# Second layer's feed-forward tokens: GpSimd writes them in bf16 and DMAs turn them, in place of TensorE transposes; first layer norm moved behind the mixer's own work

## Chip, cores, metric

One Trainium2 chip, all 8 cores. Each core runs the same program on its own sequence of the prompt (2048 tokens) and its own 16 sample sequences of 8 tokens (one tile of 128 tokens); no core waits for another. The metric is the device time of the slowest core in microseconds (us).

## What is computed

Two layers. Each has a mixer (a gated linear recurrence beside a short gated convolution), a residual and a layer norm, then a squared-ReLU feed-forward part, a residual and a second layer norm.

```python
proj = x @ w_in                                   # q f i g B C h, 512 columns each
o, s_new = _hgrn2(silu(q), log_f, k, i_val, s_hgrn)   # recurrence over tokens, state 4 x 128 x 128
o = rms_norm(o) * onorm_g * silu(g)
yc = gate_b * conv3(gate_c * h)
x = _layer_norm(ALPHA * x + concat(o, yc) @ w_out, ln1_g, ln1_b)
hid = square(relu(x @ w_ff1))                     # 1024 -> 4096
x = _layer_norm(ALPHA * x + hid @ w_ff2, ln2_g, ln2_b)
```

## The kernel before

**Tiles.** Tokens lie in 17 tiles of 128: tiles 0 to 15 are the prompt, tile 16 is the sample tile. `R` (128 x 17 x 1024, f32) holds all of them in SBUF, tokens on partitions. Matmuls need tokens with the model dimension on partitions, so each layer also needs them turned.

**The mixer.** The loop `super_(l, s)` handles two prompt tiles (i = 2s and i1 = 2s + 1) in each of 8 stages s = 0 to 7. In the second layer (l = 1) the sample tile follows, in `sample(l)`. A stage on TensorE is `project` (L555) for the blocks zf, zq, zg, zc, zh, zb, the output projection of the two tiles of the stage before (`out_projection`, L633), `values` (L564), key transposes, scores, chunk states, outputs, and `mean_square` (L619), which needs `OSQ` from ScalarE. ScalarE computes exponentials and logs, VectorE the scans, products and convolution taps (`conv_taps`, L1399, L1403, L1410; `conv_inputs`, L1376, L1380, L1386), GpSimd `centre` (L1654), `state_end` (L1660) and `scaled_gates` (L1667).

**Turned tokens of the mixer, layer 2.** `token_copy(l, i)` on ScalarE (L899) writes tile i of `R` in bf16 to `XBn` (tile 1 to `XBm`), and a DMA transpose on SP (L1854) writes it to `XTc`. There is one `XBn`, so `token_copy(l, i)` waits until the transposes of tiles up to i - 1 have landed (`xtc_ld`). The next stage's projections wait for both tiles of it (`tokens_ready`).

**First layer norm.** `first_residual` (L1242), `first_statistics` (L1246 to L1248), `first_shift` (L1252, VectorE: subtract the mean, times the gain) and `first_norm` (ScalarE: L1040, L1041, then L1047, times 1/sigma) for tiles i - 2 and i - 1 run in stage s. In stage 0 of layer 2 it is the last four tiles of layer 1's second norm (`second_shift`, `second_scale` L1052).

**The feed-forward part.** `UNITS` lists pairs (c, b): c is one of 8 blocks of 512 hidden columns, b one of 5 blocks of tokens (four of 4 tiles, one with the sample tile). `ff_up` (L666) multiplies `F1[c]` by the turned tokens `XT[b]`, `ff_down` (L691) multiplies the hidden values `HID` by `F2[c]`. `XT[b]` is made on TensorE: `ff_transpose` (L642) turns four 128 x 128 f32 pieces of `R` into one PSUM bank, and `ff_transposed` on ScalarE (L1065) adds the norm's bias and writes bf16. Block 0 is turned ahead of unit 0, blocks 1 to 3 between the matmuls of units 0 to 2, block 4 at unit 7. Units 0 to 4 also carry the sample states, 16 groups of 8 tokens: `sample_copy` (ScalarE L1072), `sample_outputs` (L703, L706: once, in unit 0, and it waits for `at_done`, the sample tile's masked scores, the last VectorE operation of the mixer), `sample_group` (L714, L722), `sample_keys` and `sample_state` (L1528, L1535, L1539). The states come and go over SP: four buffers `S0f`, a store (L1829) and a load (L1818) for each group.

**Order of the work.** Everything is written out by hand in one program for each engine; each engine runs its own in order. PSUM banks come from `plan_banks()`, a simulation that gives each use the bank that is free first; the user of a bank waits for the engine that empties it. By that plan, zf of stage s + 1 gets the bank of the chunk state of tile 2s + 1, which VectorE empties with `state_add` (L1353). The weights w_ff1 and w_ff2 are loaded by GpSimd's DMA queue (q0, `load_ff`, L1640 and L1641), in blocks c of 1 MB each of bf16; everything that SP issues goes over q1.

## Time and profile before

| what | us |
|---|---|
| median of 3 runs | 1659.67 (1659.27 to 1854.96) |
| the profiled execution | 1659.64 |
| its span, slowest core (core 1) | 1658.1 |
| spans of the 8 cores | 1651.8 to 1658.1 |
| busy TensorE / VectorE / ScalarE / GpSimd | 1580.5 / 1163.5 / 699.2 / 322.8 |
| mean granted TensorE clock, core 1 | 0.991 of 2.4 GHz |

Busy times are sums over an engine's instructions; an instruction that waits for a port counts as busy while it waits. Times in a timeline are us from the start of the span. In layer 2 the mixer starts at 820, its sample tile at 1114, its feed-forward part at 1139.6; the span ends at 1658.

### The profile page before, as it was taken

Reading aid. Unit: us, or ns where it says so; the run is one execution under the profiler, and the core shown is the slowest. Engines: PE = TensorE matmul, PEld = TensorE weight load, DVE = VectorE, ACT = ScalarE, POOL = GpSimd, SP = SyncE. Lnnn points to the kernel's source line nnn. Section 1 sums busy time; section 2 is a strip of 40 time slices with the busy share of each in tenths; the row PEclk is TensorE's granted clock in tenths of the full one; section 3 lists DMA queues with packets and bytes.
Section 4 is the critical chain, followed back from the end, with each engine's and each line's share of the span. In section 5 each row is a group of like instructions: output and inputs, shape, how many; then the busy total and the mean of one; then the engine's idle time right before and its main releaser. Section 6 shows DMA issues by size and latency. Waiting matters only on the chain.

```text
span 1658.1 us, 30933 instructions; the slowest of 8 cores (1651.8 to 1658.1 us)
## 1 busy us (share of the span) xinstructions
PE 1580.5 (95%) x10249; PEld 933.2 (56%) x10249; DVE 1163.5 (70%) x1940; ACT 699.2 (42%) x1336; POOL 322.8 (19%) x246
## 2 busy tenths in 40 slices
PE   5899999999999999999989999998999999999995
PEld 4777777654444444544567676776544444445442
DVE  3688888687655656667778888886776566556677
ACT  3566666652211121124377777776522211111233
POOL 2112222100550000003412221220007300000044
PEclk9999999999999999999999999999999999999998
DMA  9960011632471123032260011107413620220022
GB/s 147 175 186 14 14 19 26 118 109 74 88 115 34 19 52 52 7 71 52 34 107 14 14 19 28 20 21 128 121 54 64 115 51 1 52 51 1 13 97 107
DMA packets 67494, 102.96 MB, mean 62 GB/s; under 512 B 20688, under 2 KB 54536, under 8 KB 61196
## 3 DMA queue, kind: packets, MB, share of 16 engines
q0 software_dynamic: 8208, 56.89, 20.6%
q1 hardware_dynamic: 59132, 44.09, 9.4%
q8 instruction: 88, 1.44, 0.3%
q14 instruction: 66, 0.54, 0.1%
HBM read 135.43 MB, written 17.97 MB: 93 GB/s over the span
## 4 chain that ended last, share of the span: by engine, by line
PE 82%; DVE 6%; issue 4%; ACT 3%; DMA 3%; POOL 1%; DVEq 0%; ACTq 0%; POOLq 0%; SPq 0%
PE ps L691 28%; PE ps L666 26%; PE ps L555 16%; PE ps L633 7%; PE ps L564 2%; PE ps L642 1%; DMA XTc<-XBn 1%; DMA WIN<-w_in 1%; DMA S0f<-sh 1%; DVE R L1252 1%; DVE ST L1247 1%; DVE ST L1246 0%; DVE E L1283 0%; PE ps L722 0%; ACT XBn L899 0%
## 5 line engine op out<-in xcount | busy, mean ns | idle before, releaser
L691 PE MATMUL ps<-F,HID 128*128 128x512 bf16 x2176 | 484.0, 380 | 5.1 <-DVE HID L1584 3.9
L666 PE MATMUL ps<-XT,F 128*128 128x512 bf16 (+1 forms) x2560 | 486.8, 347 | 0.0
L1193 ACT ACTIVATE SQ<-ps 128x512 f32<-128x512 f32 (+1 forms) x320 | 170.0, 533 | 696.0 <-PE ps L666 691.4
L555 PE MATMUL ps<-XTc,WIN 128*128 128x256 bf16 (+1 forms) x3264 | 370.3, 271 | 16.6 <-DMA XTc<-XBn 12.0
L1584 DVE SCALAR_TENSOR_TENSOR HID<-ps,SQ 128x512 bf16<-128x512 f32 (+2 forms) x320 | 196.6, 617 | 254.4 <-ACT SQ L1193 251.8
L666 PEld LDWEIGHTS ps<-XT,F 128*128 128x128 bf16 x2560 | 229.6, 98 | 238.1 <-issue 0.7
L691 PEld LDWEIGHTS ps<-F,HID 128*128 128x128 bf16 x2176 | 211.7, 98 | 257.4 <-issue 9.5
L555 PEld LDWEIGHTS ps<-XTc,WIN 128*128 128x128 bf16 x3264 | 309.2, 98 | 62.1 <-issue 21.2
L1556 DVE TENSOR_TENSOR R<-ps,R 128x512 f32<-128x512 f32 x408 | 276.5, 688 | 64.3 <-PE ps L691 63.5
L633 PE MATMUL ps<-WOUT,MIX 128*128 128x512 bf16 x512 | 113.1, 379 | 4.9 <-DVE MIX L1360 3.8
L1680 POOL TENSOR_TENSOR R<-R,LNB 128x1024 f32<-128x1024 f32 x32 | 80.6, 2546 | 189.4 <-PE ps L666 157.7
L1242 DVE SCALAR_TENSOR_TENSOR R<-R,ps 128x512 f32<-128x512 f32 x136 | 86.6, 681 | 10.1 <-PE ps L633 7.6
L1252 DVE SCALAR_TENSOR_TENSOR R<-R,MV,LNG 128x1024 f32<-128x1024 f32 x66 | 86.7, 1336 | 0.2
L633 PEld LDWEIGHTS ps<-WOUT,MIX 128*128 128x128 bf16 x512 | 49.8, 98 | 62.8 <-issue 5.8
L1640 POOL DMA_DIRECT2D F<-w_ff x16 | 9.1, 570 | 386.3 <-PE ps L691 338.5
L1660 POOL TENSOR_TENSOR STMP<-STMP,EL 128x512 f32<-128x512 f32 x32 | 33.3, 1042 | 239.6 <-DVE STMP L1353 239.6
L1742 POOL TENSOR_TENSOR R<-R,LNB 128x1024 f32<-128x1024 f32 x34 | 78.9, 2360 | 0.4 <-POOL LNB L1735 0.4
L1667 POOL TENSOR_TENSOR RST<-GG,RST 128x512 f32<-128x512 f32 x32 | 48.9, 1527 | 132.0 <-ACT RST L992 132.0
L564 PE MATMUL ps<-WIN,XTc 128*128 128x512 bf16 x264 | 62.0, 379 | 0.0
L1247 DVE BATCH_NORM_STATS2 ST<-R 128x6 f32<-128x512 f32 x68 | 47.2, 694 | 7.0
L1246 DVE BATCH_NORM_STATS2 ST<-R 128x6 f32<-128x512 f32 x68 | 46.8, 688 | 4.1 <-DVE R L1556 0.5
L1654 POOL TENSOR_TENSOR GG<-E 128x512 f32<-128x512 f32 x32 | 33.6, 1049 | 76.5 <-DVE E L1283 74.8
(169 smaller groups left out, 1404.1 us busy)
## 6 DMA issues: line engine op xcount, KB each, us to landing
F<-w_ff POOLq DMA_DIRECT2D x32, 1024.0 KB, 13.7
WIN<-w_in POOLq DMA_DIRECT2D x14, 1024.0 KB, 15.2
R<-xp SPq DMA_DIRECT2D x16, 512.0 KB, 16.8
S0f<-sh SPq DMA_DIRECT2D x32, 256.0 KB, 3.1
hs<-S0f SPq DMA_DIRECT2D x32, 256.0 KB, 2.7
yp<-R SPq DMA_DIRECT2D x16, 512.0 KB, 2.7
XTc<-xtp POOLq DMA_DIRECT2D x8, 512.0 KB, 5.3
WOUT<-w_out POOLq DMA_DIRECT2D x2, 2048.0 KB, 46.4
```

Source lines behind the costliest of these rows:

```text
L555: ins = pe.matmul(ps[t.bank][:, k * n:(k + 1) * n], lhsT=WIN[blk][:, dk, col:col + 128], rhs=x[:, dk, 0:n], start=dk == 0, stop=dk == 7)
L564: ins = pe.matmul(ps[t.bank][:, 0:512], lhsT=x[:, dk, j * 128:(j + 1) * 128], rhs=WIN[WI][:, dk, :], start=dk == 0, stop=dk == 7)
L633: ins = pe.matmul(ps[t.bank][:, 0:512], lhsT=lhsT, rhs=WOUT[:, mk, half * 512:(half + 1) * 512], start=mk == 0, stop=mk == 7)
L666: ins = pe.matmul(ps[t.bank][:, 0:128 * k], lhsT=F1[f][:, dk, fc * 128:(fc + 1) * 128], rhs=XT[b][:, dk, 0:128 * k], start=dk == 0, stop=d ...
L691: ins = pe.matmul(ps[t.bank][:, 0:512], lhsT=hid[:, fk, j * 128:(j + 1) * 128], rhs=F2[f][:, fk, half * 512:(half + 1) * 512], start=u == ...
L1193: act.activation(out=SQ[fc % 2][:, 0:128 * k], in_=ps[t.bank][:, 0:128 * k], func=AF.Square).then_inc(sq_done, 1)
L1242: return dve.scalar_tensor_tensor(out=out, in0=out, scalar=ALPHA, in1=ps[t.bank][:, 0:512], op0=ALU.mult, op1=ALU.add)
L1252: dve.scalar_tensor_tensor(out=R[:, i, :], in0=R[:, i, :], scalar=MV[:, i, 0:1], in1=LNG[:], op0=ALU.subtract, op1=ALU.mult).then_inc(done, 1)
L1556: ins = dve.tensor_tensor(out=r, in0=ps[t.bank][:], in1=r, op=ALU.add)
L1584: dve.scalar_tensor_tensor(out=HID[hid][:, fc, 0:128 * k], in0=ps[t.bank][:, 0:128 * k], scalar=0.0, in1=SQ[fc % 2][:, 0:128 * k], op0=ALU ...
L1680: pool.tensor_tensor(out=R[:, i, :], in0=R[:, i, :], in1=LNB[:], op=ALU.add).then_inc(ln2_done, 1)
L1742: pool.tensor_tensor(out=R[:, i, :], in0=R[:, i, :], in1=LNB[:], op=ALU.add).then_inc(lnb_done, 1)
```

## The change

For layer 2, token blocks 0 to 3:

- TensorE's `ff_transpose` and ScalarE's `ff_transposed` are gone; layer 1 and block 4 keep them (`PE_TURNED`). The bank plan leaves these uses out too.
- GpSimd's new `turn_input(l, b)` writes R + LNB (the bias) in bf16 to four tiles `XF[b][0..3]`: blocks 0 and 1 between `load_ff(l, 0)` and `load_ff(l, 1)`, blocks 2 and 3 behind `load_ff(l, 1)`. The XF tiles lie in buffers that the mixer has finished with (WIN of `values`, WIN of zc, XTc, and XBn, XBm, a piece behind it, RST).
- SP's new `turn(l, b)` issues four DMA transposes XF to XT for each block. `turn(l, b)` waits for all transposes of block b - 1. It stands behind `load_state(1)` for block 0, behind `load_state(3)` for block 1, and ahead of the stores of groups 2 and 4 for blocks 2 and 3.
- `ff_up` for c = 0 waits for `xf_ld` in place of `fxt_done`.

In the mixer of layer 2:

- ScalarE's first `token_copy` of a stage moves from behind the value copies to behind `state_decays`, and the second from behind `state_copy(l, i1)` to where the first was.
- `first_shift` of the two tiles moves on VectorE from ahead of the second `masked_scores` to two places around `conv_taps(l, s, 0)`; the two scalings on ScalarE move behind `rms_scale` and `squares`. In stage 0 the same holds for `second_shift` and `second_scale`.

The diff, cut to its core:

```diff
+PE_TURNED = ((0, 1, 2, 3, 4), (4,))
...
+    XF = [[at("XF%d_%d" % (b, j), [128, D], BF16, o + 2048 * j) for j in range(4)]
+          for b, o in enumerate((p0 + 24576, p0 + 32768, late))]
+    XF.append([XBn, XB[1], at("XF3_2", [128, D], BF16, mix0 + 2048), at("XF3_3", [128, D], BF16, rst0)])
...
             def ff_transposes(l, b):
+                if b not in PE_TURNED[l]:
+                    return
...
+                turns = m < 3 and b + 1 in PE_TURNED[l]
+                if c == 0 and b in PE_TURNED[l]:
+                    pe.wait_ge(fxt_done, 8 * (l * len(PE_TURNED[0]) + PE_TURNED[l].index(b) + 1))
+                elif c == 0:
+                    pe.wait_ge(xf_ld, 16 * 4 * (b + 1))
...
                     state_decays(l, s)
+                    if l > 0:
+                        token_copy(l, i + 2)
...
-                    if l > 0:
-                        token_copy(l, tiles_of(s + 1)[0])
+                    if l > 0 and s < LAST - 1:
+                        token_copy(l, i + 3)
...
-                    if s > 0:
+                    if l == 0 and s > 0:
                         first_norm(l, i - 2, 2)
...
                     squares(l, i)
                     last_tap(l, s, 0, NS)
+                    state_copy(l, i1)
...
                     rms_scale(l, i)
+                    elif l > 0:
+                        first_scale(l, i - 2)
                     h_copy(l, s, 1, NS)
+                    squares(l, i1)
+                    elif l > 0:
+                        first_scale(l, i - 1)
...
+            def turn_input(l, b):
+
+                for j in range(4):
+                    i = 4 * b + j
+                    pool.wait_ge(ln1_done, nT(l, i))
+                    pool.tensor_tensor(out=XF[b][j][:], in0=R[:, i, :], in1=LNB[:], op=ALU.add).then_inc(xf_done, 1)
...
                     load_ff(l, 0)
+                    pool.wait_ge(lnb_ld, 16 * (2 * l + 1))
+                    pool.wait_ge(v_mm, T["v", l, NPT].nth)
+                    turn_input(l, 0)
+                    pool.wait_ge(zc_mm, T["zc", l, LAST, 1].nth)
+                    turn_input(l, 1)
                 pool.wait_ge(zb_mm, T["zb", l, final(l), 1].nth)
                 load_ff(l, 1)
+                if l > 0:
+                    turn_input(l, 2)
+                    pool.wait_ge(xtc_ld, 16 * NT)
+                    pool.wait_ge(wo_mm, T["wo", l, NPT - 1, 1].nth)
+                    pool.wait_ge(mixo_done, nT(l, NPT - 1))
+                    turn_input(l, 3)
                 scaled_gates(l, LAST, 0, NPT)
...
+            def turn(l, b):
+
+                if b > 0:
+                    sp.wait_ge(xf_ld, 16 * 4 * b)
+                for j in range(4):
+                    sp.wait_ge(xf_done, 4 * b + j + 1)
+                    sp.dma_start_transpose(out=XT[b][:, :, j * 128:(j + 1) * 128], in_=XF[b][j][:]).then_inc(xf_ld, 16)
...
                 load_state(1)
+                if l > 0:
+                    sp.wait_ge(zg_mm, T["zg", l, LAST, 1].nth)
+                    turn(l, 0)
                 sp.wait_ge(mixc_done, nM(l, final(l), 1))
                 load_state(2)
                 load_state(3)
+                if l > 0:
+                    turn(l, 1)
                 for g in range(16):
+                    if l > 0 and g in (2, 4):
+                        turn(l, 1 + g // 2)
```

How the order of instructions moves, at three places. First ScalarE in stage 0 of layer 2, before (XBn is a token copy, KTOK the copy of the turned keys, Q_85 the copy of zh, OSQ the squares that `mean_square` waits for, R<-R,RSTD a scaling):

```order
L1131 COPY KTOK<-ps 128x1024
L899 ACTIVATE XBn<-R 128x1024
L1040 ACTIVATE LNV<-MV 128x4
L1041 ACTIVATE RSTD<-LNV 128x4
L1018 ACTIVATE Q_85<-ps 128x512
L999 ACTIVATE OSQ<-ps 128x512
L1035 ACTIVATE Bt_82<-U_101,CONS 128x256 x2
L1052 ACTIVATE R<-R,RSTD 128x1024
L1005 CAST Sb_98<-Sst 128x512
L899 ACTIVATE XBn<-R 128x1024
```

and the same stretch of ScalarE's program after the change:

```order
L1151 COPY KTOK<-ps 128x1024
L912 ACTIVATE XBn<-R 128x1024
L1053 ACTIVATE LNV<-MV 128x4
L1054 ACTIVATE RSTD<-LNV 128x4
L1031 ACTIVATE Q_85<-ps 128x512
L1012 ACTIVATE OSQ<-ps 128x512
L1048 ACTIVATE Bt_82<-U_101,CONS 128x256 x2
L1018 CAST Sb_98<-Sst 128x512
L1068 ACTIVATE R<-R,RSTD 128x1024
```

The XBn copy behind KTOK is tile 2 before and tile 3 after; the copy of tile 2 now stands eight rows further up, right behind the state decays, and the copy of tile 3 is ahead of zh's copy and the squares.

Second, VectorE in stage 1 of layer 2, from the second tile's masked scores on, before (L1252 is `first_shift`, ATm the masked scores, the second L1353 is the `state_add` that frees the bank of the next stage's zf):

```order
L1252 SCALAR_TENSOR_TENSOR R<-R,MV,LNG 128x1024 x2
L1331 TENSOR_TENSOR ATm_94<-ps,maskP 64x4x64
L1333 TENSOR_TENSOR ATm_94<-ps,maskP 128x4x64
L1353 TENSOR_TENSOR STMP<-ps,Sst 128x512
L1376 COPY U_101<-U_101 128x2x2
L1386 TENSOR_TENSOR U_101<-ps,Q_85 128x2x256
L1346 TENSOR_TENSOR Sst<-STMP,EL_68 128x512
L1399 SCALAR_TENSOR_TENSOR Bt_82<-U_101,CONS,Bt_82 128x256 x2
L1403 SCALAR_TENSOR_TENSOR Bt_82<-U_101,CONS,Bt_82 128x256 x2
L1410 TENSOR_TENSOR MIX<-ps,Bt_82 128x512
L1353 TENSOR_TENSOR STMP<-ps,Sst 128x512
```

and after (L1276 is `first_shift` now, L1377 `state_add`):

```order
L1357 TENSOR_TENSOR ATm_94<-ps,maskP 128x4x64
L1377 TENSOR_TENSOR STMP<-ps,Sst 128x512
L1400 COPY U_101<-U_101 128x2x2
L1410 TENSOR_TENSOR U_101<-ps,Q_85 128x2x256
L1370 TENSOR_TENSOR Sst<-STMP,EL_68 128x512
L1276 SCALAR_TENSOR_TENSOR R<-R,MV,LNG 128x1024
L1423 SCALAR_TENSOR_TENSOR Bt_82<-U_101,CONS,Bt_82 128x256 x2
L1427 SCALAR_TENSOR_TENSOR Bt_82<-U_101,CONS,Bt_82 128x256 x2
L1434 TENSOR_TENSOR MIX<-ps,Bt_82 128x512
L1276 SCALAR_TENSOR_TENSOR R<-R,MV,LNG 128x1024
L1377 TENSOR_TENSOR STMP<-ps,Sst 128x512
```

Both shifts still stand ahead of the second `state_add`.

Third, GpSimd from the last `scaled_gates` of the prompt on, before (F is w_ff1, then w_ff2; F_0 for c = 0, F_1 for c = 1):

```order
L1667 TENSOR_TENSOR RST<-GG,RST 128x512
L1640 DMA F_0_107<-w_ff 128x4096
L1641 DMA F_0_110<-w_ff 128x4096
L1640 DMA F_1_108<-w_ff 128x4096
L1641 DMA F_1_111<-w_ff 128x4096
L1671 TENSOR_TENSOR RST<-GG,RST 128x512
```

and after:

```order
L1699 TENSOR_TENSOR RST<-GG,RST 128x512
L1672 DMA F_0_121<-w_ff 128x4096
L1673 DMA F_0_124<-w_ff 128x4096
L1711 TENSOR_TENSOR XF_0_107<-R,LNB 128x1024
L1711 TENSOR_TENSOR XF_1_108<-R,LNB 128x1024
L1711 TENSOR_TENSOR XF_2_109<-R,LNB 128x1024
L1711 TENSOR_TENSOR XF_3_110<-R,LNB 128x1024
L1711 TENSOR_TENSOR XF_0_111<-R,LNB 128x1024
L1711 TENSOR_TENSOR XF_1_112<-R,LNB 128x1024
L1711 TENSOR_TENSOR XF_2_113<-R,LNB 128x1024
L1711 TENSOR_TENSOR XF_3_114<-R,LNB 128x1024
L1672 DMA F_1_122<-w_ff 128x4096
```

Eight sums with two inputs in SBUF now stand between the two loads; eight more follow the second.

## Rows read from the trace of the kernel before

**Rows 1.** The page, part 1: busy us, share of the span, instructions.

```profile
PE 1580.5 (95%) x10249; PEld 933.2 (56%) x10249; DVE 1163.5 (70%) x1940; ACT 699.2 (42%) x1336; POOL 322.8 (19%) x246
```

**Rows 2.** Groups by line, 820 to 1658: busy, mean ns | idle before, releasers.

```profile
L555 PE MATMUL ps<-XTc,WIN 128*128 128x256 bf16 (+1 forms) x1728 | 191.8, 269 | 16.5 <-DMA XTc<-XBn 12.0 <-DVE GG L1323 3.6 <-DVE STMP L1353 0.3
...
L642 PE MATMUL ps<-ident,R 128*128 128x128 f32 x136 | 18.0, 281 | 0.3 <-ACT XT L1065 0.3
```

**Rows 3.** Windows: us, busy PE, PEld, DVE, ACT, POOL, clock, DMA share, GB/s.

```profile
894.09:931.24 37.15, 34.46 (x282) 25.75 (x283) 30.55 (x54) 26.74 (x51) 9.72 (x8) 1.00 0.09 16
...
1041.82:1078.65 36.83, 34.47 (x283) 25.78 (x283) 30.54 (x54) 26.85 (x51) 7.26 (x7) 1.00 0.08 16
144.04:178.02 33.98, 33.98 (x284) 25.85 (x282) 28.34 (x51) 22.82 (x43) 8.03 (x8) 1.00 0.10 17
```

**Rows 4.** TensorE's timeline: start, us, engine, line, operation, idle before and releaser.

```profile
857.20 1.91 PE L555 MATMUL ps<-XTc,WIN 128*128 128x256 bf16 x16 [1.61 <-DMA XTc<-XBn]
...
1114.05 1.05 PE L555 MATMUL ps<-XTc,WIN 128*128 128x128 bf16 x16 [0.33 <-DVE STMP L1353]
```

**Rows 5.** VectorE's timeline, end of stage 2 (which begins at 931.24).

```profile
965.83 0.68 DVE L1353 TENSOR_TENSOR STMP<-ps,Sst 128x512 f32<-128x512 f32 x1
```

**Rows 6.** DMA, 815 to 826 (us to landing, last) and 846 to 848.

```profile
WOUT<-w_out POOLq DMA_DIRECT2D x1, 2048.0 KB, 28.2
...
q0 software_dynamic: 20, 0.33, 83.0%
...
XTc<-XBn SPq DMA_TRANSPOSE x1, 7.2
```

**Rows 7.** DMA: 1139 to 1143.5, 1147 to 1150, and the queue over 1095 to 1112.

```profile
S0f<-sh SPq DMA_DIRECT2D x1, 256.0 KB, 14.7
...
q0 software_dynamic: 70, 0.44, 93.2%
q1 hardware_dynamic: 54, 0.03, 4.7%
...
q1 hardware_dynamic: 1056, 0.26, 8.1%
```

**Rows 8.** GpSimd's bias sums (page, part 5); GpSimd's and VectorE's timelines, around 71, 1636.

```profile
L1742 POOL TENSOR_TENSOR R<-R,LNB 128x1024 f32<-128x1024 f32 x34 | 78.9, 2360 | 0.4 <-POOL LNB L1735 0.4
...
71.42 1.34 POOL L1667 TENSOR_TENSOR RST<-GG,RST 128x512 f32<-128x512 f32 x1 [6.46 <-ACT RST L992]
...
71.28 1.63 DVE L1403 SCALAR_TENSOR_TENSOR BS<-US,CONS,BS 128x128 f32<-128x128 f32 x2
...
1635.92 13.53 POOL L1680 TENSOR_TENSOR R<-R,LNB 128x1024 f32<-128x1024 f32 x5
...
1636.78 2.57 DVE L1252 SCALAR_TENSOR_TENSOR R<-R,MV,LNG 128x1024 f32<-128x1024 f32 x1
```

**Rows 9.** Timelines of TensorE and VectorE, sample tile and first units, layer 2.

```profile
1123.38 7.07 PE L633 MATMUL ps<-WOUT,MIX 128*128 128x512 bf16 x32 [1.87 <-DVE MIX L1360]
1130.29 3.66 PE L642 MATMUL ps<-ident,R 128*128 128x128 f32 x32
1133.78 5.52 PE L555 MATMUL ps<-XTc,WIN 128*128 128x128 bf16 x96
...
1145.66 0.38 PE L703 MATMUL ps<-KTOK,zeros_b 128*128 128x512 bf16 x1
...
1151.07 1.89 PE L666 MATMUL ps<-XT,F 128*128 128x512 bf16 x8
...
1192.78 3.62 PE L666 MATMUL ps<-XT,F 128*128 128x512 bf16 x16
...
1137.78 0.61 DVE L1399 SCALAR_TENSOR_TENSOR Bt<-U,CONS,Bt 128x128 f32<-128x128 f32 x2 [0.60 <-ACT Bt L1035]
```

**Rows 10.** TensorE after a wait in stage 0 (timeline), and the windows' clock there.

```profile
840.58 6.47 PE L555 MATMUL ps<-XTc,WIN 128*128 128x256 bf16 x32 [3.62 <-DVE GG L1323]
...
844.00:846.00 2.00, 2.00 (x11) 1.40 (x10) 2.00 (x3) 0.50 (x3) 0.00 (x0) 0.50 0.92 156
```

More of the change, by code:

```diff
@@ L113, in fx @@
     def fx(l, b):
-        for dk in range(8):
-            t.take("fx", (l, b, dk), 4, 12)
+        if b in PE_TURNED[l]:
+            for dk in range(8):
+                t.take("fx", (l, b, dk), 4, 12)
     def z(kind, l, s, p, hold):
@@ L236, in plan_banks @@
                 t.take("f1", (l, c, b, fc), 4 * FBLOCKS[b][1], 25)
-                if m < 3:
+                if m < 3 and b + 1 in PE_TURNED[l]:
                     for dk in TURNED[m][fc]:
@@ L373, in build_program @@
     Sb = [new("Sb%d" % k, [128, NH, 128], BF16) for k in range(2)]
+    rst0 = place
     RST = new("RST", [128, 512])
@@ L668, in ff_up @@
                     ins.then_inc(f1_mm, 1)
-                    if m < 3:
+                    if turns:
                         for dk in TURNED[m][fc]:
@@ L1041, in rstd, with first_scale @@
                 link(act.activation(out=RSTD[:, t0:t0 + k], in_=LNV[:, t0:t0 + k], func=AF.Exp, scale=-0.5))
+            def first_scale(l, i):
+                act.wait_ge(shift_done, nT(l, i))
+                act.activation(out=R[:, i, :], in_=R[:, i, :], func=AF.Copy,
+                               scale=RSTD[:, i:i + 1]).then_inc(ln1_done, 1)
             def first_norm(l, t0, k):
@@ L1045, in first_norm @@
                 for i in range(t0, t0 + k):
-                    act.wait_ge(shift_done, nT(l, i))
-                    act.activation(out=R[:, i, :], in_=R[:, i, :], func=AF.Copy,
-                                   scale=RSTD[:, i:i + 1]).then_inc(ln1_done, 1)
+                    first_scale(l, i)
             def second_scale(l, i):
@@ L1060, in ff_transposed @@
             def ff_transposed(l, b, dks):
+                if b not in PE_TURNED[l]:
+                    return
                 t0, k = FBLOCKS[b]
@@ L1147, in act_program @@
                     last_tap(l, s, 0, NS)
+                    state_copy(l, i1)
                     if norm_late:
                         second_scale(l - 1, 12)
[L1150 to L1152 removed]
+                    rms_scale(l, i)
                     if norm_late:
                         second_scale(l - 1, 13)
[L1155 removed]
+                    elif l > 0:
+                        first_scale(l, i - 2)
                     h_copy(l, s, 1, NS)
+                    squares(l, i1)
                     if norm_late:
                         second_scale(l - 1, 14)
[L1159 removed]
+                    elif l > 0:
+                        first_scale(l, i - 1)
                     last_tap(l, s, 1, NS)
@@ L1480, in dve_program @@
                         first_statistics(l, i - 1)
+                    if l == 0 and s > 0:
                         first_shift(l, i - 2)
                         first_shift(l, i - 1)
-                    elif l > 0:
-                        for k in range(12, NPT):
-                            second_shift(l - 1, k)
                     masked_scores(l, s, 1, i1)
@@ L1492, in dve_program @@
                     state_decay(l, s, 1, i1)
-                    conv_taps(l, s, 0, NS)
+                    if l > 0 and s > 0:
+                        first_shift(l, i - 2)
+                    elif l > 0:
+                        second_shift(l - 1, 12)
+                        second_shift(l - 1, 13)
+                    conv_taps(l, s, 0, NS)
+                    if l > 0 and s > 0:
+                        first_shift(l, i - 1)
+                    elif l > 0:
+                        second_shift(l - 1, 14)
+                        second_shift(l - 1, 15)
                     state_add(l, i1)
```

12 lines of the change are left out of this document (3 added, 9 removed).

## The prediction

> **What bounds the kernel now.** I read the page's busy shares first: TensorE is busy 95% of the span [rows 1], so a gain must be TensorE work taken away or a wait of TensorE ended, and the groups by line for layer 2 say which exist. There the change aims at two things: 12.0 us in which the mixer's projections wait for the token transposes, and the f32 turnings of L642 [rows 2], 32 of them in 3.49 us, so 0.109 us each when packed, 128 of them 14.0 us [rows 9]. The windows give the size of the first: five stages of layer 2 take (1078.65 - 894.09) / 5 = 36.9 us each, a stage of layer 1 with the same matmuls 33.98 [rows 3]. All gone, that would be some 2.9 us in each stage. Then I looked at what is late next in each place: the timelines of VectorE and GpSimd, and the DMA windows.
>
> The sum is made against the profiled execution, 1659.64 us (span 1658.1), 0.03 below the median of the runs.
>
> **Stages 2 to 6 of the mixer.** Both token copies come some 8 us earlier, and the wait that they caused was under 2 us [rows 4], so their transposes are down in time. What is late next is the bank of zf: it is free when VectorE's second `state_add` has ended. TensorE already waits for it where no transpose is late: at 1114.05 [rows 4]. Before, that `state_add` ended at 966.51, 35.3 us into a stage that began at 931.24 [rows 5]. Both shifts of 1.25 us still stand ahead of it. Added up in the new order (scores 0.7, state add 0.6, convolution input 0.75, wait for GpSimd's product until 28.2, decay 0.65, shift 1.25, taps 2.65, shift 1.25, state add 0.65, from 25.7 on) it ends at 34.65; GpSimd's scaled gates of 1.27 us now fall between taps and second shift and push it to some 35.1. A stage takes 35.3, not 34.0: a gain of 1.6 us, five times: -8.0. Stage 7 waited for this already: 0.
>
> **Stage 0.** Here the copy of tile 3 stands ahead of zh's copy and the squares, and it waits until tile 2's transpose has landed. A transpose issued at 844.28 took 7.2 us, with no packet of its queue q1 among those of 846 to 848, because q0 was loading w_out until 822.8 + 28.2 = 851 [rows 6]. Issued at some 837 it lands at 851.5 just the same. So ScalarE stands from 843 to 851.5, the squares come at 853.8 (TensorE wanted them at 851.3), and VectorE, in order, does convolution input (853.4), decay, two shifts, taps, two shifts and then the `state_add` that stage 1 needs: 864.1 in place of a start at 857.20 [rows 4], +7. TensorE idles some 5 us before; after an idle of 3.62 us it ran at the lower clock of 1.2 GHz, 32 matmuls in 6.47 in place of 3.66, 2.8 lost [rows 10]. Stage 1, before 36.9, becomes 35.3 + some 2: +0.5. The mixer together: -8.0 + 7 + 0.5 = -0.5.
>
> **The sample tile and unit 0.** What is added to GpSimd is 16 sums of two SBUF operands, 2.36 us each by the nearest f32 sums [rows 8], back to back in streams of four. The row to read is how such a stream lives with VectorE. At 1636.78 a shift, L1252, took 2.57 us (1.27 alone), begun inside one of five sums that took 13.53 in place of 11.8. At 71.42 GpSimd's product began during VectorE's L1403 and took 1.34; the next L1403, 0.35 alone, ran only behind it: two in 1.63 [rows 8]. One waits for the other's whole instruction, and the waiting one goes next. So under a stream VectorE gets one operation with two SBUF inputs between two sums, 2.36 + its own time each.
>
> The Trainium skill says it as a rule (SBUF — State Buffer, "Who interferes with whom"): VectorE instructions with two SBUF inputs, and copies and tensor_scalar in two-port modes, share an exclusive port pair with GpSimd, and the loser blocks fully. By that rule the `sample_keys` (L1528) would wait too, which no row here shows; with it two or three more waits of up to 2.36 us, without it the sum below.
>
> Walk through, on before's clock, with each stream beside VectorE's program:
> - Values of the sample tile end at 1123.38 - 1.87 = 1121.5 [rows 9]: stream 0. Of VectorE's next operations four (L1299, L1305, twice) take some 0.4 each (an estimate from two of half their width in 0.61, [rows 9]) and have two SBUF inputs; they end at 1133.3, not 1124.6. The gates follow on ScalarE and VectorE, and the bank of the last half of `out_projection` (zg's) comes free at 1135.8; TensorE gets there at 1128.6, so 7.2 us idle, then 2.8 for the clock. The six sample projections, 5.4 us before [rows 9], end at 1146.5.
> - XT[0] is no bound: its transposes sit behind the load of F for c = 0, which moves until 1136, and are down by 1141.6 (1056 packets each; 8.1% of 17 us is 1.4 us of all engines for one, [rows 7]).
> - Stream 1 starts with zc's end at 1144.7, stream 2 right behind the load of c = 1, then two sums of block 3. In that time VectorE has the taps of both halves, eight operations of 0.31 [rows 9], and one copy between: nine waits. Half 0 takes 4 x 2.7 = 10.8, half 1 13.4, with the load and small work between: `masked_scores` end at 1170.8.
> - Unit 0's `sample_outputs` (L703, at 1145.66 before, [rows 9]) waits for them. TensorE has started unit 0 at 1147, stands from 1150.5 to 1170.8, then has half of unit 0 left, 5 us with its sample group, and the clock: unit 1 starts at 1179.6, where it was 1151.07 [rows 9]: +28.5.
> - SP's states 2 and 3 and the transposes of block 1 wait for the same VectorE work (1170.1) and then for F of c = 1, on q0 until 1173: XT[1] is down by 1178.5. It is hidden by the wait just named.
>
> For the queue the rows are a load of 256 KB in 14.7 us, and 54 packets of q1 beside 70 of q0 in 3 us [rows 7]. The Trainium skill's rule (DMA: Bandwidth & Descriptors, "Queues, rings and completion order") is turns by packet, whatever their size. Turns by packet fit 54 to 70; q1 packets are small, so 1056 of them would take longer than the load lasts. By that rule as by a queue wholly shut out, XT[1] lands behind the load, and the sum is the same.
>
> **Units 1 and 2.** Each is 64 matmuls at 6.91 / 32 = 0.216 us and four sample groups of about 0.45 (an estimate from their spacing): 15.6 us, without turnings. VectorE has 17 us in unit 1, and SP's chain of store and load (3.75 us for a group) has 10 us of transposes put into it: copies of groups 8 and 9 wait. I take 2.8 for both. Unit 3 starts at 1179.6 + 31.2 + 2.8 = 1213.6, before 1192.78 [rows 9]: +20.8. Behind it nothing changes. The 32 evictions of L1065 that ScalarE loses I cost at nothing: it is busy 42% [rows 1] and waits for VectorE in this stretch; without the lock they would still stand beside TensorE's work.
>
> **Sum.** 1659.64 - 0.5 + 20.8 = 1679.9, so 1680.0.
>
> **Unknown prices.** GpSimd's sum with a bf16 output has no row; the f32 one takes 2.36, the longest with a wait in it 3.3. I take 2.36; at 3.3 the streams cost up to a third more, +8. A lower one would be no less than the 1.0 of a 512-wide operation times two, -3. Wait for a copy or not: -2.4. The clock costs 2.8 or nothing twice: -5.6. The own range of this case is 1668 to 1692.
>
> **Rivals.**
> - Only the queues bite. VectorE's operations slip past the streams, because GpSimd's sums leave gaps. For it: L1654 and L1660 run beside VectorE all through the mixer with little harm. Against it: [rows 8], twice. Then XT[0] comes at 1141.6, TensorE was ready at 1136.1; 2.8 for the clock; XT[1]'s fourth transpose is issued at 1145.4 with F of c = 1 starting at 1145.7, and lands at 1161.7; 2.8 again, 31.2 for two units, 1 for the states: 1196.7, +3.9, less 0.5 in the mixer: 1663.
> - The change does what it says (not slower). The streams fall into VectorE's waits for ScalarE, and each block's transposes land before its unit. It decides from the point at which all four transposes of block 1 are down before the load of c = 1 moves, and tile 2's before that of w_out. For it: GpSimd has nothing else to do there. Then stage 0 gives +1.2 and stage 1 -1.6, with -8.0 that is -8.4; in the tail the 14.0 of turnings go. 1659.6 - 8.4 - 14.0 = 1637.
> - Slower by over 2%. The last sums, of tiles 14 and 15, and the four transposes of block 3 fall into unit 1 and 2, where SP's chain and VectorE (17 us of work in 15.6) have no slack; every further wait of 2.36 then delays a group, a state load and TensorE. With the six or so `sample_keys` and state products under them that is 14 us more: 1694. Against it: most of these sums are done before unit 1.
>
> **How the numbers follow.** Streams and lock as worked out: 0.55. Queues only: 0.2. Full gain: 0.13. Slower by over 2%: 0.12. The predicted time is that of the first. The range takes in 1668 to 1692 with the queue rival and half of what lies beyond on both sides: 1646 to 1696. Faster by over 2% (below 1626.5) needs more than both aims together, 0.02; slower by over 2% (above 1692.9) 0.12; within 2%, about what a measurement of this kernel can tell from no change, 0.86.
>
> **What the profile after would show.** Right: starts of stages 3 to 7 some 35.3 us apart, the wait for XTc gone and one for VectorE's STMP there; ScalarE idle for 8 us ahead of XBn in stage 0; L1299, L1305 and the taps of the sample tile at 2.5 us and more each beside GpSimd's sums; TensorE idle for 20 us ahead of `sample_outputs`; no idle of note for XT. Wrong: taps of the sample tile at 0.31 each, or unit 1 starting before 1160; then the second or third case holds. A wait of TensorE for XT of over 5 us speaks for the queues.

## The result, and the profile after

The changed kernel takes 1690.1 us, 1.0168 of before (95% interval 1.012 to 1.022): slower, by 28 us, where 1680 was forecast; the interval leaves open whether it is slower by more than 2%. Ratios are of undisturbed executions alone; in some others the cores of one die show a lower clock and take longer. The profiled execution took 1690.75 us with a span of 1689.2 on core 3, 31.1 us longer than the span of before, which was that of core 1. Of the 31.1, 2.9 were there when the mixer of layer 2 began, before any of the changed work, as the first lines of TensorE in it show, before (core 1) and after (core 3):

```profile
820.47 3.77 PE L555 MATMUL ps<-XTc,WIN 128*128 128x256 bf16 x33
...
823.33 2.89 PE L563 MATMUL ps<-XTc,WIN 128*128 128x256 bf16 x25
```

Such starts differ from core to core, 817.8 to 821.1 before and 817.7 to 823.3 after. Where places on the clock are compared below, 2.9 us of the difference are this start.

The page of the changed kernel, busy shares, against [rows 1]:

```profile
PE 1573.3 (93%) x10121; PEld 921.4 (55%) x10121; DVE 1192.5 (71%) x1940; ACT 683.7 (40%) x1304; POOL 362.4 (21%) x262
```

TensorE has 128 turnings less and 7.2 us less busy time, GpSimd 16 sums and 39.6 us more. Its groups by line, from 820 on, show that the waits for the token transposes [rows 2] are gone in the mixer and others stand in their place (L563 is L555 of before, L1377 is L1353, L1347 is L1323):

```profile
L563 PE MATMUL ps<-XTc,WIN 128*128 128x256 bf16 (+1 forms) x1728 | 194.1, 271 | 15.3 <-DVE STMP L1377 11.7 <-DVE GG L1347 3.5
```

**The mixer.** TensorE's timeline at the starts of stages 1, 2, 3 and 7:

```profile
865.96 3.18 PE L563 MATMUL ps<-XTc,WIN 128*128 128x256 bf16 x16 [4.68 <-DVE STMP L1377]
902.50 1.91 PE L563 MATMUL ps<-XTc,WIN 128*128 128x256 bf16 x16 [0.73 <-DVE STMP L1377]
938.69 1.91 PE L563 MATMUL ps<-XTc,WIN 128*128 128x256 bf16 x16 [2.04 <-DVE STMP L1377]
...
1078.63 1.91 PE L563 MATMUL ps<-XTc,WIN 128*128 128x256 bf16 x16 [0.84 <-DVE STMP L1377]
```

Stage 1 starts 8.8 us later than before [rows 4], so stage 0 itself takes 42.6 us in place of 36.7, 5.9 more. Stages 1 and 2 take 36.5 and 36.2 us, those from 938.69 on 35.0 each in place of 36.9 [rows 3]. The sample tile is reached at 1113.67, 0.4 before its time [rows 4]; from its own start the mixer takes 290.3 us in place of 293.6. Over the eight cores it takes 289.6 to 291.5, before 292.9 to 293.9: a gain of 2.6 us on average, which the later start hides. ScalarE's timeline in stage 0 shows where the 5.9 come from:

```profile
838.57 1.04 ACT L912 ACTIVATE XBn<-R 128x1024 bf16<-128x1024 f32 x1
...
853.86 1.06 ACT L912 ACTIVATE XBn<-R 128x1024 bf16<-128x1024 f32 x1 [7.73 <-DMA XTc<-XBn]
```

Tile 3's copy waits for tile 2's transpose, and everything behind it on ScalarE waits with it.

**The sample tile and unit 0.** GpSimd's timeline (L1711 are the new sums, L1672 and L1673 the issues of a load of F), then VectorE's beside it:

```profile
1121.35 10.23 POOL L1711 TENSOR_TENSOR XF<-R,LNB 128x1024 bf16<-128x1024 f32 x4 [0.57 <-PE ps L572]
1142.59 9.40 POOL L1711 TENSOR_TENSOR XF<-R,LNB 128x1024 bf16<-128x1024 f32 x4 [11.01 <-PE ps L563]
1151.94 0.57 POOL L1672 DMA_DIRECT2D F<-w_ff  x1
1152.50 0.55 POOL L1673 DMA_DIRECT2D F<-w_ff  x1
1153.04 9.24 POOL L1711 TENSOR_TENSOR XF<-R,LNB 128x1024 bf16<-128x1024 f32 x4
1162.23 2.34 POOL L1711 TENSOR_TENSOR XBn<-R,LNB 128x1024 bf16<-128x1024 f32 x1
1164.53 2.33 POOL L1711 TENSOR_TENSOR XBm<-R,LNB 128x1024 bf16<-128x1024 f32 x1
```

```profile
1142.65 4.80 DVE L1423 SCALAR_TENSOR_TENSOR Bt<-U,CONS,Bt 128x128 f32<-128x128 f32 x2 [0.61 <-ACT Bt L1048]
1147.55 4.59 DVE L1427 SCALAR_TENSOR_TENSOR Bt<-U,CONS,Bt 128x128 f32<-128x128 f32 x2
1152.31 0.42 DVE L1434 TENSOR_TENSOR MIXS<-ps,Bt 128x256 bf16<-128x256 f32 x1 [0.17 <-DVE Bt L1427]
1152.65 14.27 DVE L1404 COPY U<-SCT 128x64 f32<-128x64 f32 x1
...
1168.35 0.61 DVE L1423 SCALAR_TENSOR_TENSOR Bt<-U,CONS,Bt 128x128 f32<-128x128 f32 x2 [0.59 <-ACT Bt L1048]
```

A bf16 sum takes 2.35 us. Four taps of 0.35 each end one behind each of the first four sums. Then a copy of 64 columns, 0.19 where nothing is beside it, stands 14.27 us and ends when the sixth sum has; the taps behind it run free. The Trainium skill's rule (SBUF — State Buffer, "Who interferes with whom") is that whoever issues first has the shared port pair for its whole instruction, while the other blocks fully. The taps fit it, with one sum waited out by each; the copy blocks too, but for six sums, and by the rule it would be one. TensorE's timeline there:

```profile
1134.52 3.57 PE L641 MATMUL ps<-WOUT,MIX 128*128 128x512 bf16 x8 [6.16 <-DVE GG L1347]
...
1144.45 3.62 PE L679 MATMUL ps<-XT,F 128*128 128x512 bf16 x16
1168.96 0.59 PE L716 MATMUL ps<-KTOK,zeros_b 128*128 128x512 bf16 x1 [20.89 <-ACT KTOK L1107]
...
1179.56 3.61 PE L679 MATMUL ps<-XT,F 128*128 128x512 bf16 x16 [1.01 <-DMA XT<-XF]
```

Unit 1 starts at 1179.56, 28.5 us later than before [rows 9].

**Units 1 and 2.** The windows from the start of unit 1 to that of unit 2, unit 2 to 3 (columns as in [rows 3]):

```profile
1179.56:1199.03 19.47, 15.38 (x96) 7.68 (x97) 18.64 (x29) 6.92 (x12) 4.92 (x2) 1.00 0.71 150
1199.03:1223.60 24.57, 17.24 (x99) 8.20 (x97) 14.18 (x26) 4.55 (x8) 0.00 (x0) 0.86 0.57 139
```

In unit 1 VectorE is busy 18.6 of 19.5 us. In unit 2 it isn't. There SP's queue and TensorE's timeline show what is late:

```profile
1199.54 1.25 SPq L1869 DMA_TRANSPOSE XT<-XBn  x1
1200.87 1.22 SPq L1869 DMA_TRANSPOSE XT<-XBm  x1
1202.19 2.92 SPq L1869 DMA_TRANSPOSE XT<-XF  x2
1205.20 0.52 SPq L1894 DMA_DIRECT2D hs<-S0f  x1
1207.82 0.38 SPq L1876 DMA_DIRECT2D S0f<-sh  x1
```

```profile
1213.70 0.24 PE L727 MATMUL ps<-QT,Sb 128*128 128x8 bf16 x4 [2.51 <-ACT Sb L1090]
1217.92 0.59 PE L735 MATMUL ps<-VTOK,KM 128*128 128x128 bf16 x4 [3.97 <-DVE KM L1560]
1218.30 5.14 PE L704 MATMUL ps<-F,HID 128*128 128x512 bf16 x16
...
1223.60 3.62 PE L679 MATMUL ps<-XT,F 128*128 128x512 bf16 x16
```

Block 3's transposes hold SP for 5.6 us ahead of the store of a state, whose buffer the next load needs; the load lands late, ScalarE's copy of it (L1090) waits, its squares wait behind the copy, then HID and KM on VectorE. Unit 3 starts at 1223.60, 30.8 later than before, and the span ends 31.1 later. Without the 2.9 us of the start these are 27.9 and 28.2, which is what the ratio says.

### The profile page after: what moved, and what is told of

It reads as the page before. It is cut to its first block, busy times and chain, and to the rows that moved or that the text cites. A ratio compares the mean times of both kernels' runs of the same rounds, so it can differ in the third digit from the quotient of the medians.

```text
span 1689.2 us, 30651 instructions; the slowest of 8 cores (1682.4 to 1689.2 us)
## 1 busy us (share of the span) xinstructions
PE 1573.3 (93%) x10121; PEld 921.4 (55%) x10121; DVE 1192.5 (71%) x1940; ACT 683.7 (40%) x1304; POOL 362.4 (21%) x262
## 4 chain that ended last, share of the span: by engine, by line
PE 76%; DVE 10%; issue 5%; DMA 4%; ACT 2%; POOL 1%; SPq 1%; DVEq 0%; ACTq 0%; POOLq 0%
PE ps L704 27%; PE ps L679 25%; PE ps L563 14%; PE ps L641 6%; PE ps L572 2%; DMA S0f<-sh 1%; DMA WIN<-w_in 1%; DVE R L1276 1%; DVE Bt L1427 1%; DVE Bt L1423 1%; DVE U L1404 1%; DMA XTc<-XBn 1%; DVE STMP L1377 1%; DMA hs<-S0f 1%; SPq L1869 1%
## 5 line engine op out<-in xcount | busy, mean ns | idle before, releaser
L563 PE MATMUL ps<-XTc,WIN 128*128 128x256 bf16 (+1 forms) x3264 | 372.3, 272 | 15.5 <-DVE STMP L1377 11.9
L563 PEld LDWEIGHTS ps<-XTc,WIN 128*128 128x128 bf16 x3264 | 310.8, 99 | 61.6 <-issue 19.4
L1276 DVE SCALAR_TENSOR_TENSOR R<-R,MV,LNG 128x1024 f32<-128x1024 f32 x66 | 88.7, 1356 | 0.2
L1672 POOL DMA_DIRECT2D F<-w_ff x16 | 9.1, 571 | 368.6 <-PE ps L704 339.4
L1699 POOL TENSOR_TENSOR RST<-GG,RST 128x512 f32<-128x512 f32 x32 | 49.8, 1558 | 129.0 <-ACT RST L1005 129.0
L1271 DVE BATCH_NORM_STATS2 ST<-R 128x6 f32<-128x512 f32 x68 | 47.2, 694 | 7.0
L1048 ACT ACTIVATE Bt<-U,CONS 128x256 f32<-128x256 f32 (+1 forms) x68 | 30.6, 497 | 49.2 <-DVE U L1410 49.1
```

The costliest lines, as they stand in the source:

```text
L563: ins = pe.matmul(ps[t.bank][:, k * n:(k + 1) * n], lhsT=WIN[blk][:, dk, col:col + 128], rhs=x[:, dk, 0:n], start=dk == 0, stop=dk == 7)
L1276: dve.scalar_tensor_tensor(out=R[:, i, :], in0=R[:, i, :], scalar=MV[:, i, 0:1], in1=LNG[:], op0=ALU.subtract, op1=ALU.mult).then_inc(done, 1)
```

## The experiments

Each ratio is to the kernel before, on the same chip. The chips differ: the median of before was 1664 to 1675 us on these.

### The mixer's part alone, and its stage 0

`mixer_only` is the changed kernel with all turning by TensorE again:

```diff
-PE_TURNED = ((0, 1, 2, 3, 4), (4,))
+PE_TURNED = ((0, 1, 2, 3, 4), (0, 1, 2, 3, 4))
```

and without `turn_input` and `turn`.

> Only the mixer's part of the change: token copies, shifts and scales in their new places, all turnings of layer 2 by TensorE as before, no sums of GpSimd and no transposes of XF. By the sum of the prediction -0.5 us against before: stages 2 to 6 give back some 8 us, stage 0 loses 7 of them at the transpose that waits behind the load of w_out; so 1659 us, and the whole of the +31 that the changed kernel shows comes from the turning. Rival: the mixer's part costs more than the trace of the changed kernel shows, because the tail is entered with other work outstanding: 1665 or more. Second rival: it gains its full 2.9 us in each of six stages: 1645.

Measured: 0.999 (0.997 to 1.001). The mixer's part can't be told from nothing, as summed, and the loss is the turning's. By the trace, from its own start, the mixer takes 290.1 to 294.0 us, 291.3 on average, in place of 293.2. `mixer_late3` adds to it:

```diff
-                    if l > 0 and s < LAST - 1:
+                    if l > 0 and 0 < s < LAST - 1:
                         token_copy(l, i + 3)
...
                     state_copy(l, i1)
                     if norm_late:
+                        token_copy(l, i + 3)
                         second_scale(l - 1, 12)
```

> As mixer_only, but in stage 0 of layer 2 alone the copy of tile 3 stands where it stood before, behind the copy of the second half's state, so ScalarE doesn't stand in front of zh's copy while tile 2's transpose waits behind the load of w_out. By the theory stage 1 starts at 857 to 859, not 866, the other stages keep their 35.0, and the time is 7 to 9 us below before: 1651 to 1653. Rival (the 7 us of stage 0 come from second_shift and second_scale in their new places, or simply move into stage 1): 1657 to 1660, as mixer_only.

Measured: 0.9958 (0.9943 to 0.9972), some 7 us. The mixer takes 286.0 to 288.0 us by core, 6.4 less than before on average. TensorE's timeline at the start of stage 1, core 3, where the mixer starts at 818.9, so that stage 0 takes 38.0 us and not 42.6:

```profile
856.85 1.91 PE L563 MATMUL ps<-XTc,WIN 128*128 128x256 bf16 x16 [2.88 <-DVE STMP L1378]
```

So one copy behind a slow transpose had eaten most of what the later stages gained.

### The sums without the transposes, the transposes without the sums

`sums_alone`: turning by TensorE, but GpSimd still writes XF, which nobody reads.

```diff
-                if l > 0:
-                    turn(l, 1)
...
+                    if l > 0 and 0 < b < 4:
+                        act.wait_ge(xf_done, 4 * b)
                     act.activation(out=XT[b][:, dk, 0:128 * k], ...
```

> The changed kernel with its 16 sums of GpSimd in place, in their order and with their waits, but no transposes of XF: the blocks of layer 2 are turned by TensorE as before, and nobody reads XF. (Three waits on sums keep buffers apart.) If VectorE's waits for the streams of sums are the cause, it stands as in the changed kernel until about 1170: copy of U of over 10 us, sample_outputs at about 1169, and unit 1 starts at 1178 to 1183, against 1151 before; the units behind take 41.7 for two as before, so 1685 to 1692 us. If the queues are the cause, it has none of it: unit 1 at 1151 to 1155, 1659 to 1664 us.

Measured: 1.0163 (1.0143 to 1.0183). TensorE's and VectorE's timelines (core 3) are those of the changed kernel:

```profile
1154.34 14.27 DVE L1408 COPY U<-SCT 128x64 f32<-128x64 f32 x1
```

```profile
1169.29 1.09 PE L650 MATMUL ps<-ident,R 128*128 128x128 f32 x4 [20.39 <-DVE U L1414]
```

The sums alone, without one transpose of XF, lose as much as the whole change does. `act_copies` is the reverse; ScalarE writes XF, without the layer norm's bias:

```diff
-                    pool.tensor_tensor(out=XF[b][j][:], in0=R[:, i, :], in1=LNB[:], op=ALU.add).then_inc(xf_done, 1)
+                    act.activation(out=XF[b][j][:], in_=R[:, 4 * b + j, :], func=AF.Copy).then_inc(xf_done, 1)
```

> The changed kernel with its transposes in place, but XF is written by ScalarE (a bf16 copy of R, 1.1 us each) in place of GpSimd's sums; the layer norm's bias is left out of the feed-forward's input. If VectorE's waits for GpSimd are the cause of the stand ahead of sample_outputs, it is gone: taps of 0.31 us each, sample_outputs by 1150, unit 1 at 1155 to 1162, held by the transposes of block 1 behind the load of F for c = 1. What SP's chain then costs in units 1 to 3 shows apart: as forecast 2.8 us for both units, or about 10 as in the changed kernel. Time 1663 to 1674 us. If the queues are the cause instead, unit 1 starts at 1175 or later and the time is 1685 or more.

Measured: 1.0101 (1.0081 to 1.0121). The times expected are 1.002 to 1.009 of before by the one theory and 1.015 or more by the other, so it lies between. VectorE never stands, but a wait takes its place that was not forecast: unit 0 stands for XT[0] on seven of eight cores, 15.6 to 25.2 us. TensorE on core 6 and, for the same core, the queues of 1142 to 1154 and the last of the four transposes:

```profile
1157.01 5.89 PE L679 MATMUL ps<-XT,F 128*128 128x512 bf16 x15 [18.18 <-DMA XT<-XF]
```

```profile
q0 software_dynamic: 244, 1.87, 94.4%
q1 hardware_dynamic: 244, 0.06, 3.8%
...
XT<-XF SPq DMA_TRANSPOSE x1, 17.4
```

With GpSimd free of sums, its load of F for c = 1 is issued at 1138.9, and the last transpose of block 0, issued at 1140.6 on core 6, lands behind it: while the load moves, each queue sends as many packets as the other, 244, but q1's hold 0.06 MB and q0's 1.87. On core 3 the four were issued from 1123.8 to 1130.7, and the load at 1130.2; TensorE waited 5.8 us and the span was 1659.3. The sums had hidden this: they held the load back until 1151.9. Each half of the change is a loss alone, and the two overlap.

### SP's chain

`turns_act`: the transposes of blocks 2 and 3 are ScalarE's, one behind each quarter of units 1 and 2.

```diff
-                    if l > 0 and g in (2, 4):
-                        turn(l, 1 + g // 2)
...
+                        if l > 0 and m in (1, 2) and m + 1 in DT:
+                            turn(l, m + 1, fc)
```

> The changed kernel, but the eight transposes of blocks 2 and 3 are issued by ScalarE, one behind each quarter of units 1 and 2, and SP's chain of stores and loads of the states has none in it. Theory: of the 44.0 us from unit 1 to unit 3, 10 over the 34.0 forecast come from SP's chain: block 3's transposes are issued from 1199.5 to 1205.1 and group 4's store, its load, ScalarE's copy of it and, in ScalarE's order, the squares stand behind them. Then unit 1 still starts at about 1179.6, unit 3 at 1214 to 1217 and not 1223.6, and the time is 6 to 9 us below the changed kernel: ratio to before 1.011 to 1.013. Rival: the states are late because the loads and stores share the engines with the loads of F and the transposes, whoever issues these, or because VectorE is full: unit 3 at 1221 or later, ratio 1.015 to 1.017.

Measured: 1.0147 (1.0127 to 1.0167), a smaller gain than expected and near the 1.015 of the rival. The windows of units 1 and 2, core 0:

```profile
1182.83:1201.55 18.72, 15.12 (x95) 7.61 (x96) 17.79 (x29) 7.12 (x12) 3.33 (x2) 1.00 0.71 156
1201.55:1221.34 19.79, 16.97 (x97) 8.15 (x97) 15.05 (x27) 4.52 (x8) 1.39 (x1) 0.91 0.70 160
```

38.5 us in place of 44.0: unit 2 gives back 4.8 of its 9 lost, unit 1 next to nothing; VectorE is busy 17.8 of its 18.7 us. Over the eight cores the two units take 35.8 to 39.3 us in place of 41.3 to 44.0. So SP's chain was about half of what was missing. Of these 5.5 us 3.5 show in the ratio, which by itself can't be told from that of the changed kernel.

### What shuts VectorE out

`copies_first` sets both copies of U ahead of the sample tile's convolution:

```diff
+                    for p in range(2):
+                        two = convolution_views(l, LAST, p, 128)[0]
+                        dve.tensor_copy(out=two, in_=src).then_inc(tail_done, 1)
                     for p in range(2):
                         conv_inputs(l, LAST, p, 128)
                         conv_taps(l, LAST, p, 128)
```

> The changed kernel, but both small copies of U from SCT stand ahead of the sample tile's convolution, where no sum runs, so that no one-input copy meets the second stream. The trace has one copy of 14.27 us, which ended only with the last of six sums, while operations with two inputs each waited for one sum. Theory: a copy in the fast mode loses every turn, an operation of two inputs gets every second one; then the four taps of the second half take 2.4 us each, beside sums, and masked_scores end at about 1165 in place of 1170.9: 5 to 6 us less than the changed kernel, ratio to before 1.013. Rival: which operation loses is by chance or by what stands behind it, and VectorE waits until the stream has ended in any case: masked_scores at 1170, no difference (1.016 to 1.017).

Measured: 1.0152 (1.0123 to 1.0182). Now the next copy, TAILS from U, takes 13.78 us and masked_scores start at 1169.67. `no_copies` gives that copy to ScalarE too:

```diff
+                        act.copy(out=out, in_=u[:, :, :, 8:10]).then_inc(dve_tail, 1)
```

> The changed kernel with no one-input copy of VectorE left in the sample tile's convolution while sums run: the copies of U from SCT stand ahead of it, those of TAILS from U are ScalarE's. Theory, after copies_first, in which the next copy in the order took the wait (13.78 us): a copy waits until the stream of sums has ended, an operation with two SBUF inputs for one sum. So now the four taps of the second half take 2.4 us each, and masked_scores end 8.5 us after the taps of the first half have ended beside the product, some 5 us earlier than in the changed kernel; KM, a one-input operation too, still waits for the end of the stream (3.5 us earlier than it stands in the changed kernel), so unit 1 starts 3 to 5 us earlier and the ratio is 1.013 to 1.015. Rival: VectorE stands until the stream has ended whatever comes next: 1.016 to 1.017, and a tap of the second half with over 10 us.

Measured: 1.017 (1.0146 to 1.0195). The theory falls. VectorE, core 2:

```profile
1151.34 13.07 DVE L1428 SCALAR_TENSOR_TENSOR Bt<-U,CONS,Bt 128x128 f32<-128x128 f32 x1 [0.89 <-ACT Bt L1048]
```

A tap of two inputs stands as long as the copies did. What the second stream had, and no other, is the two issues of a load directly ahead of it. `load_between` puts them behind block 2's sums:

```diff
-                load_ff(l, 1)
                 if l > 0:
                     turn_input(l, 2)
+                load_ff(l, 1)
+                if l > 0:
```

> The changed kernel with GpSimd's load of F for c = 1 issued behind block 2's sums in place of ahead of them: eight sums (blocks 1 and 2) then run without a DMA issue between, and the two sums of tiles 12 and 13 follow it. What is open: VectorE stood for the whole second stream (14.27, 13.78 and 13.34 us, whatever operation was next), but got a turn at every sum of the first streams and of the six sums in hybrid23, which had no DMA issue directly ahead of them. Theory A, the issues of the load directly ahead shut VectorE out until the stream behind them ends: now it gets turns through all eight sums, the second half's taps are 2.4 us each, masked_scores end at 1160 to 1163 in place of 1170.9, and only what comes beside the last two sums stands. The block 1 transposes come free of the load too: ratio 1.009 to 1.013. Theory B, the shutting out hangs on block 2's sums themselves (where they write, or how long the stream is): VectorE stands until the end as before: 1.015 to 1.017.

GpSimd and VectorE, core 0:

```profile
1139.77 18.69 POOL L1711 TENSOR_TENSOR XF<-R,LNB 128x1024 bf16<-128x1024 f32 x8 [11.01 <-PE ps L563]
1158.41 0.57 POOL L1672 DMA_DIRECT2D F<-w_ff  x1
...
1159.52 2.37 POOL L1711 TENSOR_TENSOR XBn<-R,LNB 128x1024 bf16<-128x1024 f32 x1
1161.82 2.36 POOL L1711 TENSOR_TENSOR XBm<-R,LNB 128x1024 bf16<-128x1024 f32 x1
```

```profile
1149.83 1.74 DVE L1404 COPY U<-SCT 128x64 f32<-128x64 f32 x1
...
1152.20 1.67 DVE L1420 COPY TAILS<-U 128x64 f32<-128x64 f32 x1
1153.79 4.82 DVE L1423 SCALAR_TENSOR_TENSOR Bt<-U,CONS,Bt 128x128 f32<-128x128 f32 x2
1158.71 5.88 DVE L1427 SCALAR_TENSOR_TENSOR Bt<-U,CONS,Bt 128x128 f32<-128x128 f32 x2
```

Through eight sums on end copies and taps alike get a turn at the end of each; the tap that began during the issues waits past both sums behind them. So theory A holds for VectorE's turns, though not for the time. The time is no better, 1.0186 (1.0137 to 1.0236), as B would have it, for another reason: the load now lies on block 1's transposes, and TensorE waits 5.5 to 8.4 us for XT on cores 0 to 3.

### The second stream's price, and the repairs together

`sums_behind` holds that stream back until VectorE is through:

```diff
                 load_ff(l, 1)
                 if l > 0:
+                    pool.wait_ge(at_done, nA(l, NPT))
                     turn_input(l, 2)
```

> The changed kernel with one wait more: block 2's sums and those of tiles 12 and 13 stand behind the sample tile's masked_scores of VectorE. If the second stream is what holds VectorE from 1152.7 to 1167, the taps of the second half run in 0.3 us each, masked_scores end at 1155 to 1156, and what is late next is XT[1] (SP's states 2 and 3, then four transposes behind the load of F that starts at 1152): unit 1 starts at 1163 to 1169 and not 1179.6, so 10 to 16 us come back less what VectorE then owes in units 0 to 2 to sums that now run there: ratio 1.008 to 1.012. Rival: sums in units 0 and 1 cost as much as they did ahead: 1.014 to 1.017.

Measured: 1.0124 (1.0091 to 1.0157). masked_scores end at 1156.9, and KM, L1560, gets a turn among the sums (2.18 and 1.83 us). But XT[1] is late on every core, by 6.6 to 9.8 us, and unit 1 starts at 1167.6 to 1182.5, on core 0 at 1174.35:

```profile
1174.35 4.83 PE L679 MATMUL ps<-XT,F 128*128 128x512 bf16 x15 [8.60 <-DMA XT<-XF]
```

`repaired` is `no_copies` with tile 3 late and with ScalarE's transposes:

> The changed kernel with three repairs: tile 3's copy late in stage 0 (7 us, as mixer_late3), transposes of blocks 2 and 3 issued by ScalarE (3.5 us by the ratio, 5.5 by the trace), and no copies in the second stream (as no_copies, 3 to 5 us). If they add up, the ratio is 1.006 to 1.009: still slower than before, because the waits of the first stream, of the first half's taps and of XT's transposes stay. Rival: with VectorE relieved the transposes of blocks 0 and 1 behind the loads of F become the bound, and the gain of the third is eaten: 1.009 to 1.011.

Measured: 1.0114 (1.009 to 1.0139): the repair by `no_copies` was none, the other two give 0.56%. `all_three` has these two and the wait of `sums_behind`:

> sums_behind together with tile 3's copy late in stage 0 (mixer_late3, -7 us) and the transposes of blocks 2 and 3 issued by ScalarE (turns_act, -3.5 us by the ratio). If they add up, 0.6 to 0.65 per cent below sums_behind: 1.002 to 1.006, so that turning all blocks by DMA just fails to pay with its worst waits taken away. Rival: the price of the queue is met in full once VectorE is free (act_copies had 15 to 25 us for XT[0] on seven cores): 1.008 or more.

Measured: 1.0088 (1.0056 to 1.012): above the range, though its interval reaches into it. TensorE still stands 7.3 to 10.0 us for XT[1] on cores 0 to 3.

### Only the last blocks by DMA

`hybrid3` is `mixer_late3` with block 3 alone turned by DMA, its sums behind the first HID of unit 0, its transposes ScalarE's; `hybrid23` has blocks 2 and 3:

```diff
-PE_TURNED = ((0, 1, 2, 3, 4), (4,))
+PE_TURNED = ((0, 1, 2, 3, 4), (0, 1, 2, 4))
...
+                    pool.wait_ge(hid_done, 4 * nU(l, 0) + 1)
+                    turn_input(l, 3)
```

> The mixer's part with tile 3 late in stage 0 (as mixer_late3, 0.996 of before), and of the turning only block 3 by DMA: its four sums stand behind the first HID of unit 0, its transposes are issued by ScalarE in unit 2. It takes 32 turnings, 3.5 us, off TensorE. Theory: the sums meet VectorE only in the units, where most of its operations read a bank and at most one copy waits for each (1.25 in place of 0.34), so they cost little; but VectorE is nearly full there (17 us a unit), so 0 to 3.5 us come back: ratio 0.994 to 0.996. Rival: every further wait of VectorE delays a state group and TensorE: 0.998 or more.

> As hybrid3, with blocks 2 and 3 by DMA: eight sums behind the first HID of unit 0, 64 turnings or 7.0 us off TensorE. Theory: 0.992 to 0.996, if the sums of block 2 are done by 1165 and its transposes, issued in unit 1, land before unit 2. Rival: the stream of six sums in unit 0 holds VectorE's KM copies, so state groups 0 to 3 and with them SP's chain come late: 0.998 to 1.004.

Measured: 0.9949 (0.9929 to 0.9968) and 0.9965 (0.9953 to 0.9977). Units 0 to 2 take 48.6 to 52.5 us by core in `hybrid3`, 49.8 to 53.2 before, and 52.3 to 56.2 in `hybrid23`, with 32 turnings less again: there VectorE's KM and state products wait beside the stream of six (1.16, 1.58 and 2.00 us on core 5), and TensorE stands up to 4.6 us for KM or a state. What part of that the sums have, and what part the states' own chain, no run separates. Both kernels beat before and the changed kernel, but is it the turning? `hybrid3` and `mixer_late3` again, on one chip:

> The same kernel as hybrid3, on the same chip as mixer_late3_again. Its trace had units 0 to 3 in 48.6 us against 53.2: if that is a gain of the whole, it is 0.993 to 0.995 of before, 2 to 4.6 us below mixer_late3_again. Rival: the end gives it back: no difference between the two.

> The same kernel as mixer_late3, for the comparison with hybrid3 on one chip: 0.995 to 0.997 of before, stage 1 of layer 2 again starting at 857 to 859 and units 0 to 3 in 53.2 us.

Measured: 0.9955 (0.9939 to 0.9971) and 0.996 (0.9946 to 0.9975). No difference can be told. Unit 2 takes 17.3 to 18.0 us in place of 18.6, but units 0 and 1 together vary from core to core by more than that, 31.2 to 35.0 in the two kernels. What beats before is the mixer's order with tile 3's copy late.

## Why the prediction came out as it did

- **Mixer, -0.5 in all.** The mechanism is right, the size somewhat too small: from its own start the mixer took 3.2 us less than before on the cores that set the spans, 2.6 on average. That the trace's clock shows -0.4 is the start of layer 2, 2.9 us later. Stage 0 cost 5.9 for a forecast 7; the late stages took 35.0 for a forecast 35.3, stage 2 still 36.2. That tile 3's copy in stage 0 is what costs is borne out by `mixer_late3`; that tile 2's transpose was slow because of the load of w_out rests on the rows of the queue, as no run moved that load.
- **Stream 0.** TensorE idle 6.2 us for a forecast 7.2 ahead of the last half of `out_projection`; unit 0 started at 1144.45, forecast 1147.
- **Streams 1 and 2.** Forecast: nine waits of one sum each, masked_scores done at 1170.8. They were done at 1170.9, unit 1 started at 1179.56 (forecast 1179.6). The end is right and the way to it half wrong: four operations waited for a sum each, one for six. Both come to the same, since either way VectorE is through when GpSimd is. That the places on the clock agree to 0.1 us is luck besides: a start 2.9 us late and a mixer 2.7 us better than forecast cancel.
- **"XT[0] is no bound", "XT[1] is hidden".** Right here but for 1.0 us, for which unit 1 waits for XT[1], and only since the sums held the load of F back and VectorE was late already. `act_copies` shows 15 to 25 us for XT[0] on most cores, `sums_behind` 8.6 for XT[1]. The rival in which only the queues bite, 1663, priced its wait for XT[0] from the 8.1% of 17 us at 5.5 us: too low by 10 and more.
- **Units 1 and 2: the step that failed.** "I take 2.8 for both" was 12.8 (44.0 against 31.2). Named were SP's 10 us of transposes and VectorE's 17 us in 15.6, and both were taken as slack for each other. They add: 5.5 us go with SP's transposes (`turns_act`). Of the 7.3 that stay there over 31.2, 3.1 are unit 1's and 4.2 unit 2's, in both of which TensorE waits for KM. In unit 1 of the changed kernel VectorE was busy 18.6 us, with KM twice at 1.25 in place of 0.34 beside the last two sums. The 15.6 us for a unit without turnings was too low in itself: unit 2 of `hybrid3` and `hybrid3_again`, with neither turnings nor transposes on SP, took 17.3 to 18.1. How much of the rest is VectorE's load and how much the states' chain isn't shown. The rival that ends slower had this mechanism, at 14 us, and was held unlikely since most sums are done before unit 1. They were; but the transposes behind it weren't.
- **"Behind it nothing changes".** Right: +30.8 at unit 3, +31.1 at the end.
- **"The own range of this case is 1668 to 1692".** The prices given with it add up to less: 1680 - 3 - 2.4 - 5.6 = 1669 and 1680 + 8 = 1688, below the 1690 measured.

The Trainium skill's rule of turns by packet (DMA: Bandwidth & Descriptors, "Queues, rings and completion order") fits `act_copies`: 244 packets of q1 beside 244 of q0 in 12 us, the former 0.06 MB, the latter 1.87. Turns by packet give a queue little when its packets are small.
